# Up-projections with 512-column matmuls and an add, modulation sums spread from the gates on, merges interleaved

## The chip, the cores and the metric

One Trainium2 chip, of which one core runs the whole program as one launch. The metric is the device time in microseconds (us). TensorE is written PE (its weight loads PEld), VectorE DVE, ScalarE ACT, GpSimd POOL, SyncE SP.

## The reference

Two blocks of a transformer on 256 tokens of width 2048, all in float32, with 256 context tokens and 256 memory tokens. What bears on this change is the first block:

```
sh1, sc1, g1, sh2, sc2, g2 = split(silu(c) @ w_ada + b_ada, 6)      # c: one row of 2048; w_ada: 2048 x 12288
h = modulate(rms_norm(x, norm1_w), sh1, sc1)
... = split(h @ w_in)                            # gated linear attention, differential attention: ya, yb
g_a, g_b = split(sigmoid(h @ w_gate + b_gate))                        # 2048 x 4096
x = x + g1 * ((g_a * (ya @ w_proj_gla) + g_b * (yb @ w_proj_diff)) @ w_out)
h2 = modulate(rms_norm(x, norm2_w), sh2, sc2)
u = h2 @ w_up                                                         # 2048 x 11264
u = conv over tokens (3 taps, per feature) + conv_b;  gate, val = split(u)
x = x + g2 * ((silu(gate) * val) @ w_down)                            # 5632 x 2048
```

The second block (three kinds of attention over w_in_2, and w_out_2) follows, and a last norm.

## The kernel before

**Precision.** Every weight is float32 and is split into two float32r parts, hi and lo; so is every activation. A product is three matmuls: hi x a0, hi x a1, lo x a0 (`three`, line 678), where a0 and a1 are the two parts of the activation.

**The stream.** `Stream` (line 164) writes out by hand the order of all 857 weight chunks of up to 128 x 1024 words (512 KB). SP issues their transfers in that order (line 511) into raw slots: four of them all the time, six more early on, and three more from job gate7 to job uv1. A slot is free again when DVE has split its chunk (or summed it). There are three kinds of chunk: 645 are split (kind 0), 84 multiplied as they are (kind 1), 128 summed (kind 2). For a split chunk s, ACT rounds the raw words to hi (`round_chunk`, line 1337; it first waits for PE to have finished chunk s - 3, as there are three pairs of split buffers), DVE makes lo = raw - hi (`rest_chunk`, line 1912), and PE multiplies (`gemm_chunk`, line 639; all its matmuls stand at line 660). At step n of a job's loop ACT and DVE work on chunk n + 2 while PE is at about n; behind each chunk, each engine does one step of side work by a generator (`next(side)`).

**Jobs.** A job is one 512-column panel of weights, mostly 8 chunks of 2 rows of 128 (k) each. In order: gk, ga, gv, dk, dv, gq, gr, dq, then gate0 to gate7 (64 chunks, with the attention as side work, `mixers`), pg0 to pg3 and pd0 to pd3 (the two projections, 4 chunks each), out0 to out3, ug0, uv0, ug1, ... uv5 (up-projections for gate and value, i = 0 to 5), downa0 to downa3, ug6 to uv10, downb0 to downb3, and the second block. The two up jobs of one i are a group of 16 chunks.

**Modulation sums.** silu(c) @ w_ada is cut into 24 parts of 512 columns, 8 chunks each. Parts 0 to 7 are multiplied on PE, parts 8 to 23 summed on DVE: per chunk two multiply-adds of 128 x 512 (`sum_chunk`, line 1960; line 1973). `beside` (line 251) places these chunks at regular spacing beside the chunks of jobs: parts 8 to 15 beside gv0 to dv1, 16 to 19 beside pg0 to out3 (32 sums in 64 steps), 20 to 23 beside ug0 to uv5 (from step 14 on, one in 2.5). After a part's last sum PE folds it over the partitions into bank 5 (`ada_fold`, line 735; line 757, two matmuls in the records), and DVE adds it to the bias rows (`spread_keep`, line 1984; line 1991), which POOL has fetched (line 582).

**An up job.** `features` (line 695) keeps hi and lo as weights and moves 256 columns of activation; two feature tiles share a PSUM bank. ug uses banks 0 and 1, uv 2 and 3 (`BANKS`, line 138). When the job is done ACT writes the middle tap and the bias from PSUM to SBUF (`centre`, line 1687; line 1694), DVE adds the two outer taps from PSUM (`taps`, line 2341; lines 2352 and 2354) and frees the bank. Then ACT takes a tanh, and DVE gates (2372), multiplies (2375) and splits (1939, 1941). This is side work, set by r = chunk within the group (`hidden_units`, lines 1698 and 2362): for ug the middle tap on r = 8 and 9, the outer taps on 9 and 10; for uv those of r = 0 and 1, and 1 and 2, of the next group; gating, product and split on 3, 4 and 5.

**Merging.** After the steps of each pd job DVE merges both banks at once (lines 2281 to 2290): (1 + tanh) x bank, plus the pg half, then a split into hi and lo that out0 reads: four instructions per bank, between waits for PE's last product and for each other. Out jobs move the weights (512 columns) past activations (`tokens`, line 704); after each, DVE adds to x1 and ACT squares it.

Of the kernel before, what the change touches and what calls it, by code (L numbers as in the profile page):

```python
# [12 lines left out]
ALU = mybir.AluOpType  # L13
# [47 lines left out]
def shape_constants():  # L61
# [11 lines left out]
    def rotation(half):  # L73
# [48 lines left out]
       ("qn0", 2112, 384), ("qn1", 2496, 384), ("ks", 3200, 192), ("kvw", 3392, 460)]  # L122
O2_PAIRS = [6, 7, 4, 5, 0, 1, 2, 3]
# [16 lines left out]
for _names in (["gq", "gr0", "gr1", "dq0", "dq1"] + [f"{k}{n}" for k, c in (("gate", 8), ("pg", 4), ("pd", 4), ("out", 4))  # L140
                                                      for n in range(c)],
               [f"u{'gv'[v]}{i}" for i in range(KF // 4) for v in range(2)],
# [21 lines left out]
class Stream:  # L164
# [4 lines left out]
    def __init__(self):  # L169
# [5 lines left out]
        for a in range(8):  # L175
            for i in range(8):
                if (a, i) in KEYS_IN:
# [73 lines left out]
    def beside(self, jobs, ada, parts, num, den, first=0):  # L251
# [4 lines left out]
        at = {}  # L256
        for n, x in enumerate(todo):
            at.setdefault(first + n * num // den, []).append(x)
        for n, (name, c) in enumerate((name, c) for name, chunks in jobs for c in chunks):
            self.add(name, [c])  # L260
            s = self.counts[0] - 3
            for a, i in at.pop(n - 2, ()):
                self.sums_at.setdefault(s, []).append((a, i))
                self.add(f"ada{a}", [ada[a][i]], 2)
                if i == len(ada[a]) - 1:
                    self.fold_at[s + 2] = self.keep_at[s + 3] = a
        assert not at

    def before(self, name):


        tiles, turns = 0, [0] * 4
        for job in self.job:
# [6 lines left out]
            tiles += len(BANKS[job]) - 1  # L280

# [31 lines left out]
def build(nc, dram, out_dram, x_spill):  # L313
    st = Stream()
    ctx = ExitStack()
    with ctx:
# [313 lines left out]
        def _(pe):  # L630
            mm = nc.tensor.matmul
            turns = [0] * 4
# [6 lines left out]
            def gemm_chunk(job, q, products):  # L639
# [11 lines left out]
                for m in range(tiles):  # L651
                    key = todo[0][m][0]
                    b = key // 2
                    if first and turns[b] and key not in opened:
                        pe.wait_ge(S(f"bank_emptied{b}"), turns[b])
                    for k in range(kt):
                        _, out, pairs = todo[k][m]
                        for n, (lhsT, rhs) in enumerate(pairs):
                            end = final and k == kt - 1 and n == len(pairs) - 1
                            last = mm(out, lhsT, rhs, start=first and key not in opened, stop=end,  # L660
# [34 lines left out]
            def features(s, act, width=512, m=P):  # L695

                def products(k, hi, lo):
# [3 lines left out]
                            for n, c in enumerate(range(0, width, m))]  # L701
                return products
# [32 lines left out]
            def ada_fold(a):  # L735
# [15 lines left out]
                else:  # L751
# [1941 lines left out]
```

## Time and profile before

| what | before |
|---|---|
| median of 3 runs | 2309.18 us (2307.85 to 2311.18) |
| the profiled execution | 2309.0 us, of it span 2307.2 |
| granted TensorE clock, mean over the span | 0.994 |
| PE, DVE, ACT busy | 2235.6, 1486.6, 1026.8 us |
| read from HBM | 454.2 MB, 198 GB/s over the span |

The span goes from the first to the last instruction. Busy time is the union of an engine's instructions. Matmuls overlap in a pipe, so the mean duration of one is longer than the distance from one to the next. Clock 1.00 is 2.4 GHz, half of it 1.2. Job ends were found by counting the matmuls of line 660 in the timeline.

### The profile page before, as it was taken

What the parts mean: (1) busy time and instruction counts of PE and PEld (TensorE: products, weight loads), DVE (VectorE), ACT (ScalarE), POOL (GpSimd) and SP (SyncE); (2) the same over time, 40 slices, a digit from 0 to 9 for tenths busy, and PEclk for the clock granted to TensorE, in tenths of its full rate; (3) what the DMA queues carried; (4) which work ended last, traced back from release to release, by engine and by line L of the source; (5) the groups of instructions that cost most, each with busy time, mean ns of one, the idle gap of its engine ahead of it and who ended that gap; (6) DMA issues with size and microseconds to landing.
All of it is one profiled execution on the core that took longest, in us unless ns stands there. A gap on an engine that the chain in (4) does not pass through costs nothing.

```text
span 2307.2 us, 37356 instructions
## 1 busy us (share of the span) xinstructions
PE 2235.6 (97%) x15465; PEld 2007.1 (87%) x15465; DVE 1486.6 (64%) x2116; ACT 1026.8 (45%) x1410; POOL 52.7 (2%) x68
## 2 busy tenths in 40 slices
PE   5899999999999999999999999999999999999998
PEld 2577877999988999779999988999978998999986
DVE  2347866487576579777888854566675644576664
ACT  3134343354555633344444433444454434454443
POOL 3000000021000000000000000000000000000000
PEclk9999999999999999999999999999999999999999
DMA  9956766454444578866777655555555566534454
GB/s 364 379 163 208 250 191 216 132 148 137 139 135 129 186 248 287 284 236 203 229 245 258 226 190 192 183 183 183 183 178 194 171 189 200 171 129 137 129 199 148
DMA packets 249738, 458.75 MB, mean 199 GB/s; under 512 B 18995, under 2 KB 43889, under 8 KB 248160
## 3 DMA queue, kind: packets, MB, share of 16 engines
q1 hardware_dynamic: 246496, 442.47, 59.4%
q0 software_dynamic: 2496, 9.69, 1.2%
q10 hardware_dynamic: 576, 4.19, 0.5%
q8 instruction: 122, 2.00, 0.4%
q14 instruction: 48, 0.39, 0.0%
HBM read 454.20 MB, written 2.10 MB: 198 GB/s over the span
## 4 chain that ended last, share of the span: by engine, by line
PE 83%; DVE 7%; DMA 3%; DVEq 2%; ACT 2%; issue 1%; SPq 1%; ACTq 0%; POOLq 0%; POOL 0%
PE psum L660 74%; DVE fast L1919 2%; PE psum L637 2%; DVE sbuf L1973 1%; DMA sbuf<-in_w_ada 1%; DMA sbuf<-in_w_up 1%; ACT fast L1335 1%; PE psum L1169 1%; DVEq L1972 1%; PE psum L916 1%; PE psum L971 1%; DVE fast L1941 1%; PE psum L731 1%; PE psum L1199 1%; PE psum L990 1%
## 5 line engine op out<-in xcount | busy, mean ns | idle before, releaser
L660 PE MATMUL psum<-fast,fast 128*128 128x256 f32 (+1 forms) x13424 | 2028.1, 312 | 14.6 <-DVE fast L1919 12.4
L660 PEld LDWEIGHTS psum<-fast,fast 128*128 128x128 f32 x13424 | 1845.0, 190 | 186.6 <-issue 41.3
L1919 DVE TENSOR_TENSOR fast<-sbuf,fast 128x1024 fp32r<-128x1024 f32 (+5 forms) x685 | 784.1, 1153 | 661.9 <-ACT fast L1335 654.1
L1335 ACT ACTIVATE fast<-sbuf 128x1024 fp32r<-128x1024 f32 (+4 forms) x689 | 681.9, 997 | 1024.0 <-PE psum L660 882.8
L1973 DVE SCALAR_TENSOR_TENSOR sbuf<-sbuf,sbuf 128x512 f32<-128x512 f32 x210 | 157.9, 752 | 20.2 <-DMA sbuf<-in_w_ada 2.7
L1335 ACT ACTIVATE sbuf<-psum 128x512 f32<-128x512 f32 (+4 forms) x193 | 86.1, 469 | 93.6 <-PE psum L660 48.2
L637 PE MATMUL psum<-sbuf,sbuf 128*128 128x128 f32 (+2 forms) x349 | 59.2, 286 | 19.3 <-DMA sbuf<-in_consts 10.1
L637 PEld LDWEIGHTS psum<-sbuf,sbuf 128*128 128x128 f32 (+2 forms) x349 | 43.3, 147 | 30.1 <-DMA sbuf<-in_consts 10.1
L1941 DVE TENSOR_TENSOR fast<-sbuf,fast 128x512 fp32r<-128x512 f32 (+1 forms) x61 | 53.4, 876 | 4.9 <-issue 0.4
L1694 ACT ACTIVATE sbuf<-psum,sbuf 128x256 f32<-128x256 f32 x88 | 44.1, 551 | 0.0
L2354 DVE SCALAR_TENSOR_TENSOR sbuf<-psum,sbuf,sbuf 128x255 f32<-128x255 f32 x88 | 38.5, 479 | 3.3
L1526 ACT ACTIVATE sbuf<-psum,sbuf 128x512 f32<-128x512 f32 x32 | 22.0, 688 | 39.2 <-DVE sbuf L2173 38.3
L2352 DVE SCALAR_TENSOR_TENSOR sbuf<-psum,sbuf,sbuf 128x255 f32<-128x255 f32 x88 | 38.2, 476 | 0.0
L1939 DVE CAST fast<-sbuf 128x512 fp32r<-128x512 f32 (+1 forms) x61 | 31.5, 516 | 4.8 <-ACT sbuf L1401 1.6
L731 PE MATMUL psum<-sbuf 128*32 128x256 f32 x200 | 16.3, 436 | 15.1 <-DMA sbuf<-in_w_ada 15.1
L572 POOL TENSOR_TENSOR sbuf<-sbuf,sbuf 128x1024 f32<-128x1024 f32 x8 | 19.3, 2413 | 499.7 <-ACT sbuf L1335 442.9
L731 PE MATMUL psum<-sbuf,sbuf 128*32 128x256 f32 x312 | 25.1, 433 | 5.4 <-DMA sbuf<-in_w_ada 5.2
L1169 PE MATMUL psum<-sbuf 128*128 128x256 f32 (+1 forms) x112 | 25.6, 333 | 0.0
L731 PEld LDWEIGHTS psum<-sbuf 128*32 128x32 f32 x200 | 5.5, 117 | 22.4 <-DMA sbuf<-in_w_ada 11.8
L1973 DVE SCALAR_TENSOR_TENSOR sbuf<-sbuf,sbuf,sbuf 128x512 f32<-128x512 f32 x30 | 22.5, 752 | 2.5
L1953 DVE TENSOR_TENSOR sbuf<-psum,sbuf 128x8 f32<-128x8 f32 x8 | 1.3, 164 | 34.5 <-PE psum L747 34.5
L1660 ACT ACTIVATE sbuf<-sbuf 128x512 f32<-128x512 f32 x16 | 10.1, 632 | 29.7 <-DVE sbuf L2301 29.7
(265 smaller groups left out, 956.5 us busy)
## 6 DMA issues: line engine op xcount, KB each, us to landing
sbuf<-in_w_ada SPq DMA_DIRECT2D x192, 512.0 KB, 5.1
sbuf<-in_w_up SPq DMA_DIRECT2D x176, 512.0 KB, 4.6
sbuf<-in_w_in SPq DMA_DIRECT2D x154, 512.0 KB, 3.7
sbuf<-in_w_down SPq DMA_DIRECT2D x88, 512.0 KB, 3.9
sbuf<-in_w_gate SPq DMA_DIRECT2D x64, 512.0 KB, 3.6
sbuf<-in_w_out SPq DMA_DIRECT2D x64, 512.0 KB, 4.8
sbuf<-in_w_proj_gla SPq DMA_DIRECT2D x16, 512.0 KB, 4.7
sbuf<-in_w_proj_diff SPq DMA_DIRECT2D x16, 512.0 KB, 6.2
```

The costliest lines, as they stand in the source:

```text
L637: return nc.tensor.transpose(out, in_, C("ident", n)[:, 0:n])
L660: last = mm(out, lhsT, rhs, start=first and key not in opened, stop=end, skip_group_check=True)
L731: last = mm(bank(ROWS_BANK[a], 0, T)[r, :], csil[:, k, :], w[:, j, T * h:T * h + T], start=k < 2, stop=k >= 14, skip_group_check=True)
L1169: last = mm(out, lhsT, rhs, start=k == 0, stop=k == len(terms) - 1)
L1335: return A(out, in_, ACT.Copy, scale=scale)
L1694: last = A(ftap[s][:, m, :], src[:, m % 2 * T:(m % 2 + 1) * T], ACT.Identity, bias=V("conv_b", f), scale=V("conv_w", 2 * KF + f))
L1919: last = tt(lo, raw, hi.bitcast(F32), ALU.subtract)
L1939: v.tensor_copy(hi, x)
L1941: return tt(lo, x, hi.bitcast(F32), ALU.subtract)
L1973: last = stt(sums, w[:, j, :], csil[:, k, 0:1], sums, ALU.mult, ALU.add)
L2352: last = stt(y[:, 1:T], u[:, 0:T - 1], w, y[:, 1:T], ALU.mult, ALU.add)
L2354: last = stt(y[:, 0:T - 1], u[:, 1:T], w, y[:, 0:T - 1], ALU.mult, ALU.add)
```

## The change

Up jobs: a feature tile gets a bank of its own (ug banks 0 to 3, uv 4 to 7). One matmul of 512 columns makes hi x a0 in its first half and hi x a1 in its second, one of 256 adds lo x a0 to the first half. ACT copies the second halves to SBUF, DVE adds them to the first halves in PSUM, then taps follow as before, one r later. Sums: 16 of parts 16 and 17 go beside the gate jobs, 16 beside pg to out, 32 beside ug0 to uv5 at chosen steps; folds of parts 16 to 23 get steps of their own. Merges become side work, one bank behind each of the first two splits of the next job. The semaphores of the second block's compression become two counters.

```diff
+UP_SUMS = [16 * i + r for i in range(6) for r in (6, 7, 9, 12, 13, 15)][:32]
+for _i in range(KF // 4):
+    BANKS[f"ug{_i}"], BANKS[f"uv{_i}"] = (0, 1, 2, 3), (4, 5, 6, 7)
...
-                     ("dv0", panel("w_in", 5152, 512)), ("dv1", panel("w_in", 5664, 512))], ada, range(8, 16), 2, 3)
+                     ("dv0", panel("w_in", 5152, 512)), ("dv1", panel("w_in", 5664, 512))], ada, range(8, 16), [n * 2 // 3 for n in range(64)])
...
-        for n in range(8):
-            self.add(f"gate{n}", panel("w_gate", 512 * n, 512))
+        self.beside([(f"gate{n}", panel("w_gate", 512 * n, 512)) for n in range(8)], ada, (16, 17),
+                    [1 + 15 * n // 4 for n in range(16)], {})
...
-                    + [(f"out{n}", panel("w_out", 512 * n, 512)) for n in range(4)], ada, range(16, 20), 15, 8)
+                    + [(f"out{n}", panel("w_out", 512 * n, 512)) for n in range(4)], ada, (18, 19),
+                    [6 + 2 * n for n in range(8)] + [31 + 3 * n for n in range(8)], {4: 16, 8: 17, 24: 18, 56: 19})
...
-        self.beside(ups[:KFA // 2], ada, range(20, 24), 5, 2, 14)
+        self.beside(ups[:KFA // 2], ada, range(20, 24), UP_SUMS, {36: 20, 52: 21, 68: 22, 100: 23})
...
+        for step, a in (folds or {}).items():
+            self.fold_at[base + step] = self.keep_at[base + step + 1] = a
...
                     if first and turns[b] and key not in opened:
-                        pe.wait_ge(S(f"bank_emptied{b}"), turns[b])
+                        if b == 5 and 20 in st.folded_before(st.nth[g]):
+                            pe.wait_ge(S("g2_kept"), len(st.folded_before(st.nth[g])))
+                        if b < 4:
+                            pe.wait_ge(S(f"bank_emptied{b}"), turns[b])
+                        else:
+                            pe.wait_ge(S("value_banks_emptied"), 4 * (turns[b] - 1) + b - 3)
...
+            def wide(first, act):
+
+                def products(k, hi, lo):
+                    return [(2 * b, cut(bank(b), 2, T),
+                             [(hi[:, m * P:(m + 1) * P], act[:, :, k, :]),
+                              (lo[:, m * P:(m + 1) * P], act[:, 0, k, :], bank(b, 0, T))])
+                            for m, b in enumerate(range(first, first + 4))]
+                return products
...
+                    if turns[5]:
+                        pe.wait_ge(S("value_banks_emptied"), 4 * (turns[5] - 1) + 2)
                     last = mm(bank(5), C("ones"), sums, start=True, stop=True)
...
-                    gemm(f"u{'gv'[v]}{i}", features(v, hL), norm2_chunk if (i, v) == (0, 0) else None)
+                    if (i, v) == (0, 1):
+                        pe.wait_ge(S("units_read"), 8)
+                    gemm(f"u{'gv'[v]}{i}", wide(4 * v, XR[:, 0, :, :, :]), norm2_chunk if (i, v) == (0, 0) else None)
...
+            def copy_halves(s, i):
...
+                for b in range(2):
+                    filled(f"u{'gv'[s]}{i}", 2 * b)
+                    filled(f"u{'gv'[s]}{i}", 2 * b + 1)
+                    copy(ftap[s][:, 2 * b:2 * b + 2, :], cut(banks(4 * s + 2 * b), 2, 2, T)[:, :, 1, :]
+                         ).then_inc(S("halves_copied"), 1)
...
-            for n in range(4):
-                steps(f"pd{n}")
+            def merges(n):
                 for b in range(2):
...
                     split_values(XR[:, 0, 0, f:f + 2, :], XR[:, 0, 1, f:f + 2, :], ptmp[b]).then_inc(S("merged"), 1)
+                    yield
+
+            for n in range(4):
+                steps(f"pd{n}")
+                side = merges(n)
...
+            def halves(s, i):
+
+                for b in range(2):
+                    dve.wait_ge(S("halves_copied"), 4 * i + 2 * s + b + 1)
+                    pair = cut(banks(4 * s + 2 * b), 2, 2, T)
+                    tt(pair[:, :, 0, :], pair[:, :, 0, :], ftap[s][:, 2 * b:2 * b + 2, :], ALU.add).then_inc(S("halves_added"), 1)
...
-                    if r in (9, 10):
-                        taps(0, i, r - 9)
-                    if i > first and r in (1, 2):
-                        taps(1, i - 1, r - 1)
+                    if r == 8:
+                        halves(0, i)
+                    if r in (10, 11):
+                        taps(0, i, r - 10)
+                    if i > first and r == 0:
+                        halves(1, i - 1)
+                    if i > first and r in (2, 3):
+                        taps(1, i - 1, r - 2)
```

ACT copies halves on r = 8 and 0 and writes the middle taps on r = 9 and 10, and 1 and 2.

## Rows read from the trace of the kernel before

**Rows 1.** The page, section 1: busy us, share of the span, instructions.

```profile
PE 2235.6 (97%) x15465; PEld 2007.1 (87%) x15465; DVE 1486.6 (64%) x2116; ACT 1026.8 (45%) x1410; POOL 52.7 (2%) x68
```

**Rows 2.** The stretches (gates; pd; out; first up jobs; later ones).

```profile
core 0: us, PE busy (x) PEld busy (x) DVE busy (x) ACT busy (x) POOL busy (x), PEclk, DMA share, GB/s
...
584.30:822.90 238.60, 238.60 (x1762) 215.03 (x1762) 143.94 (x210) 136.52 (x208) 2.03 (x4) 1.00 0.48 153
...
868.10:919.80 51.70, 48.57 (x389) 46.97 (x389) 47.60 (x61) 16.98 (x16) 1.11 (x2) 1.00 0.82 280
919.80:1016.60 96.80, 91.75 (x388) 73.14 (x386) 73.78 (x86) 37.52 (x44) 1.05 (x2) 0.98 0.83 289
...
1050.70:1309.10 258.40, 257.55 (x2121) 255.02 (x2120) 211.83 (x264) 118.54 (x138) 0.00 (x0) 1.00 0.74 238
...
1442.20:1672.60 230.40, 230.40 (x1922) 230.40 (x1921) 146.86 (x172) 105.91 (x121) 0.00 (x0) 1.00 0.58 183
```

**Rows 3.** Groups by form, PE, 1470 to 1640 us: count | busy us, mean ns | idle.

```profile
L660 PE MATMUL psum<-fast,fast 128*128 128x256 f32 x1419 | 170.4, 283 | 0.0
```

**Rows 4.** The same view inside dk1, 303.5 to 318.5 us.

```profile
L660 PE MATMUL psum<-fast,fast 128*128 128x512 f32 x68 | 15.6, 390 | 0.0
```

**Rows 5.** The same view in downa, 1345 to 1440 us.

```profile
L660 PE MATMUL psum<-fast,fast 128*128 128x512 f32 x413 | 95.6, 394 | 0.0
```

**Rows 6.** The same view in pg, 826 to 868 us.

```profile
L660 PE MATMUL psum<-fast,fast 128*128 128x256 f32 x358 | 42.3, 280 | 0.0
```

**Rows 7.** Groups by form, ACT, 1838 to 2300 us: a copy out of PSUM.

```profile
L1335 ACT ACTIVATE sbuf<-psum 128x512 f32<-128x512 f32 x22 | 13.1, 596 | 10.4 <-PE psum L660 10.3
```

**Rows 8.** Groups by form, ACT, first up jobs (1050.7 to 1309.1 us).

```profile
L1335 ACT ACTIVATE fast<-sbuf 128x1024 fp32r<-128x1024 f32 x88 | 93.3, 1060 | 140.0 <-PE psum L660 74.3 <-DMA sbuf<-in_w_up 62.3 <-DMA sbuf<-in_w_down 3.5
```

**Rows 9.** Groups by form, DVE, the same stretch.

```profile
L1919 DVE TENSOR_TENSOR fast<-sbuf,fast 128x1024 fp32r<-128x1024 f32 x88 | 106.8, 1223 | 37.6 <-ACT fast L1335 34.6 <-issue 0.4
L1973 DVE SCALAR_TENSOR_TENSOR sbuf<-sbuf,sbuf 128x512 f32<-128x512 f32 x55 | 41.4, 752 | 5.5 <-DMA sbuf<-in_w_ada 1.1
L2354 DVE SCALAR_TENSOR_TENSOR sbuf<-psum,sbuf,sbuf 128x255 f32<-128x255 f32 x44 | 19.2, 479 | 1.6
...
L2372 DVE SCALAR_TENSOR_TENSOR sbuf<-sbuf,sbuf 128x1024 f32<-128x1024 f32 x5 | 6.1, 1220 | 0.0
...
L1939 DVE CAST fast<-sbuf 128x1024 fp32r<-128x1024 f32 x5 | 3.5, 695 | 0.5
L1991 DVE TENSOR_TENSOR sbuf<-sbuf,psum 128x512 f32<-128x512 f32 x4 | 2.7, 680 | 0.0
L1970 DVE TENSOR_SCALAR sbuf<-sbuf 128x512 f32<-128x512 f32 x3 | 1.4, 481 | 0.0
```

**Rows 10.** Groups by form, PE, whole span: the folds.

```profile
L757 PE MATMUL psum<-sbuf,sbuf 128*128 128x512 f32 x16 | 8.2, 591 | 0.0
```

**Rows 11.** Waits of SP's queue, first up jobs: us, times, longest.

```profile
SPq L519 <- DVE fast L1919: 170.9, 86, 3.3
```

**Rows 12.** Waits of DVE, gate jobs (584.3 to 822.9 us).

```profile
DVE fast L1919 <- ACT fast L1335: 88.0, 50, 5.1
```

**Rows 13.** Timeline of PE, pd and out: [idle before <- releaser].

```profile
886.46 11.77 PE L660 MATMUL psum<-fast,fast 128*128 128x256 f32 x96 [0.28 <-DVE fast L1919]
899.66 11.78 PE L660 MATMUL psum<-fast,fast 128*128 128x256 f32 x96 [1.43 <-DVE fast L1919]
912.86 3.14 PE L660 MATMUL psum<-fast,fast 128*128 128x256 f32 x24 [1.42 <-DVE fast L1919]
...
928.33 23.64 PE L660 MATMUL psum<-fast,fast 128*128 128x512 f32 x96 [3.15 <-DVE fast L1919]
953.69 11.17 PE L660 MATMUL psum<-fast,fast 128*128 128x512 f32 x48 [1.71 <-DVE fast L1919]
```

**Rows 14.** Timeline of DVE around the end of pd1.

```profile
893.09 0.68 DVE L2286 SCALAR_TENSOR_TENSOR sbuf<-sbuf,psum 128x512 f32<-128x512 f32 x1
...
898.39 1.22 DVE L1919 TENSOR_TENSOR fast<-sbuf,fast 128x1024 fp32r<-128x1024 f32 x1
```

More of the change, by code:

```diff
@@ L122 @@
        ("qn0", 2112, 384), ("qn1", 2496, 384), ("ks", 3200, 192), ("kvw", 3392, 460)]
+UP_SUMS = [16 * i + r for i in range(6) for r in (6, 7, 9, 12, 13, 15)][:32]
+COMPRESSION_MULTIPLIED = {"folded": 1, "projected": 2}
+COMPRESSION_VALUES = {"blocks_ready": 1, "bounded": 2, "hidden": 3, "done": 4}
 O2_PAIRS = [6, 7, 4, 5, 0, 1, 2, 3]
@@ L249, in add, with beside @@
             self.counts[kind] += 1
-    def beside(self, jobs, ada, parts, num, den, first=0):
+    def beside(self, jobs, ada, parts, steps, folds=None):
         todo = [(a, i) for a in parts for i in range(len(ada[a]))]
-        at = {}
-        for n, x in enumerate(todo):
-            at.setdefault(first + n * num // den, []).append(x)
+        at, base = {}, self.counts[0]
+        for x, step in zip(todo, steps, strict=True):
+            at.setdefault(step, []).append(x)
+        for step, a in (folds or {}).items():
+            self.fold_at[base + step] = self.keep_at[base + step + 1] = a
         for n, (name, c) in enumerate((name, c) for name, chunks in jobs for c in chunks):
@@ L264, in beside @@
                 self.add(f"ada{a}", [ada[a][i]], 2)
-                if i == len(ada[a]) - 1:
+                if folds is None and i == len(ada[a]) - 1:
                     self.fold_at[s + 2] = self.keep_at[s + 3] = a
@@ L269, in before @@
     def before(self, name):
-        tiles, turns = 0, [0] * 4
+        tiles, turns = 0, [0] * 8
         for job in self.job:
@@ L280, in before, with folded_before @@
             tiles += len(BANKS[job]) - 1
+    def folded_before(self, s):
+        return [a for step, a in self.fold_at.items() if a >= 20 and step < s]
     def landed(self, g):
@@ L631, in _ @@
             mm = nc.tensor.matmul
-            turns = [0] * 4
+            turns = [0] * 8
             side = iter(())
@@ L654, in gemm_chunk @@
                     if first and turns[b] and key not in opened:
-                        pe.wait_ge(S(f"bank_emptied{b}"), turns[b])
+                        if b == 5 and 20 in st.folded_before(st.nth[g]):
[4 more added lines that the diff above has]
+                            pe.wait_ge(S("value_banks_emptied"), 4 * (turns[b] - 1) + b - 3)
                     for k in range(kt):
                         _, out, pairs = todo[k][m]
-                        for n, (lhsT, rhs) in enumerate(pairs):
+                        for n, (lhsT, rhs, *part) in enumerate(pairs):
                             end = final and k == kt - 1 and n == len(pairs) - 1
-                            last = mm(out, lhsT, rhs, start=first and key not in opened, stop=end,
+                            last = mm(part[0] if part else out, lhsT, rhs, start=first and key not in opened, stop=end,
                                       skip_group_check=True)
@@ L1238, in second_block @@
                             mm(bank(4, 16 * m, NCMP)[0:96, :], hrow[:, 96 * m:96 * m + 96], hsel, start=True, stop=True)
-                        mm(bank(5, 0, NCMP), hrow[:, 192:320], hsel, start=True, stop=True).then_inc(S("cmp_folded"), 1)
+                        mm(bank(5, 0, NCMP), hrow[:, 192:320], hsel, start=True, stop=True).then_inc(S("compression_multiplied"), 1)
                     if step == 48:
-                        pe.wait_ge(S("cmp_hidden"), 1)
+                        pe.wait_ge(S("compression_values"), COMPRESSION_VALUES["hidden"])
                         for m, n in ((0, P), (1, 64)):
@@ L1706, in hidden_units @@
                         A(fsig, ftap[0], ACT.Tanh, scale=0.5).then_inc(S("ffn_tanh"), 1)
-                    if i > first and r in (0, 1):
-                        centre(1, i - 1, r)
+                    if i > first and r == 0:
+                        copy_halves(1, i - 1)
+                    if i > first and r in (1, 2):
+                        centre(1, i - 1, r - 1)
                     yield
@@ L2482, in blocks @@
                                   ALU.add)
-                last.then_inc(S("cmp_blocks_ready"), 1)
+                last.then_inc(S("compression_values"), 1)
             def two(flat):
```

41 lines of the change are left out of this document (21 added, 20 removed).

## The prediction, made before the changed kernel was run

> **What bounds the kernel now.** I read the busy line of the page first [rows 1]: PE is busy for 97% of 2307.2 us, DVE for 64%, ACT for 45%. The table of stretches says where PE is not full [rows 2]: it is full in the gate jobs and in the later up jobs (1442.2 to 1672.6), and lacks 3.1 us in the pd jobs (868.1 to 919.8), 5.0 us in the out jobs (919.8 to 1016.6) and 0.9 us in the first up jobs (1050.7 to 1309.1). Only there does another engine set the time; elsewhere a change pays only if PE's own work shrinks. DVE is nearly full in pd (47.6 of 51.7 us), 76% in out, 82% in the first up jobs and 60% in the gate jobs.
>
> **The change, part by part. 1: the up jobs on PE.** A (chunk row k, feature tile) takes three 256-column matmuls now and one of 512 and one of 256 after: the columns stay 768, one matmul goes. Pace is read where PE has no idle time: busy less one mean duration, over count less one. The later up jobs give (170.4 - 0.28)/1418 = 120.0 ns for 256 columns [rows 3], so 360.0 ns for three. For 512 columns the nearest row is dk1, which too holds the weights and streams two separate stretches: (15.6 - 0.39)/67 = 227.0 ns [rows 4]. No row mixes the widths; I add them: 227.0 + 120.0 = 347.0, 13.0 ns less. There are 22 jobs x 8 chunks x 2 rows x 4 tiles = 1408 pairs: **-18.3 us**. Bounds: the dearest undisturbed 512 columns, in downa, take (95.6 - 0.39)/412 = 231.1 ns [rows 5], which leaves 8.9 ns a pair, -12.5 us; the cheapest 256 columns, in pg, take (42.3 - 0.28)/357 = 117.7 ns [rows 6], which makes it 15.3 ns, -21.5 us.
>
> The page "TensorE: Matmul & The Clock Gate" of the Trainium skill, section "Back-to-back issue gap", gives columns/2.4 + about 2.5 ns for a warm matmul; by it a removed matmul is worth 2.5 ns and the part 1408 x 2.5 = 3.5 us. The trace disagrees: 120.0 and 227.0 ns stand 13 ns above the columns at 2.4 GHz, so I keep 13.0.
>
> **2: what the second half of the bank costs ACT and DVE.** In a group of 16 chunks (ug and uv of one i) ACT makes 4 copies of 512 columns out of PSUM, 0.6 us each [rows 7]: 2.4 us on an engine that idles 140 us of these 258.4 [rows 8]. It waits for nothing new there, since the chunk rounded just before already waited for the same last product. DVE makes 4 adds of 128x512. No row shows DVE writing PSUM; reading it, a 512-column add takes 0.68 us [rows 9], the value I take. The bounds are 0.48 us, a 512-column tensor_scalar on SBUF [rows 9], and 1.22 us, the split of twice the size [rows 9]. So 2.7 us a group (1.9 to 4.9).
>
> Does that stay hidden? DVE's work in a group, from [rows 9]: 16 splits at 1.21 (19.4), 16 taps at 0.44 (7.0), three passes of 1024 at 1.22 and a cast of 0.70 (4.4), one keep of 0.68; the sums are two instructions of 0.75 each, 6.4 a group now (9.6), 6 after (9.0). Now 41.1 us against 16 x 2.88 + a fold of 1.0 (8.2 us in 8 folds [rows 10]) = 47.1 of PE; after, with the adds, 43.2 against 16 x 2.776 + 1.0 = 45.4. **DVE's share goes from 87% to 95%**: still below PE. Step by step (r is the chunk within a group) the sums lie on r = 6, 7, 9, 12, 13 and 15, the adds on 0 and 8, the taps on 2, 3, 10 and 11, the gating on 3 to 5. Against 2.78 us of PE a step, r = 2 has 3.0, r = 3 4.2, r = 5 3.1, r = 10 and 11 3.0; the arrears peak near 2 us and shrink at r = 1 and 14. DVE may be late by 3.3 us before PE waits: three pairs of split buffers let it split a chunk two ahead (5.55 us), less 1.06 of rounding [rows 8] and 1.21 of split. So no wait on paper.
>
> The transfers are as tight: after uv1 four raw slots serve chunks and sums, ACT waited 62.3 us for w_up in these jobs [rows 8] and SP 170.9 us for DVE's splits to free a slot [rows 11]. A group uses 22 slots after, 22.4 now, in 45.4 instead of 47.1 us. Now PE loses 258.4 - 88 chunks x 2.88 - 4 folds x 1.0 = 1.0 us; I take 3 us after, **+2.0** (bounds -1 and +9, the first twelve jobs losing what part 1 gave them).
>
> The waits added to PE are met early: uv0 waits for ACT's eight norm2 units, the last read at chunk 4 of ug0; ug0 needs four free banks instead of two, but the norm ahead of it needs all of out anyway; uv's banks are freed on r = 3, a fold takes bank 5 on r = 4 and DVE reads it on r = 5, the next uv job opens it on r = 8. Behind such a wait queue all of PE's matmuls, and everybody waits for those; it costs only if DVE is late by a whole chunk more.
>
> **3: 16 sums into the gate jobs.** They cost DVE 16 x 1.5 = 24 us there; DVE waited 88.0 us in that stretch for rounding, 50 times, 1.8 us each [rows 12], and PE for nothing [rows 2]. A chunk takes 3.7 us there, so the 16 more transfers (64 to 80) raise 153 GB/s to about 190, which the up jobs' 238 covers. But a sum stands ahead of DVE's part of the attention step, on which ACT's exp and a later PE step hang: **+0.3** (0 to +3). Folds keep their number; those of parts 16 and 17 move to pg, where their bias rows, which POOL asks for inside the gate jobs, are there, and that of 23 to downa.
>
> **4: pd and out.** The timeline of PE shows the five waits for splits [rows 13]: 0.28, 1.43, 1.42, 3.15 and 1.71 = 8.0 us. Their cause is on DVE's timeline [rows 14]: after pd1's last split come two merges, 893.09 to 898.39, 5.3 us without a split, so PE starves at 899.66. The new generator puts one merge (2.65 us) behind each of the next two splits. The sums that fill DVE between them thin out: 23 of the 32 lay in pd and out, 11 remain, 18 us less work. A step of split, sum and merge (1.2 + 1.5 + 2.65 = 5.35 us, only step 20) exceeds a 2.88 us chunk by 2.5, within 3.3. The merge waits for no product any more, as the split before it already did; pd2 and out0 get their banks two steps later but in time. The 3.15 us wait also halved the clock for a while: the granted clock is 0.98 over these 96.8 us, 0.02 x 96.8 = 1.9 us [rows 2], which comes back too. Of 9.9 us I keep back 1.4, since the split after a row addition of out still hangs on ACT's squares: **-8.5** (-10 to -4).
>
> Semaphores merged into counters cost nothing: each keeps one producer in the same order.
>
> **Sum.** The profiled execution took 2309.0 us (span 2307.2 plus 1.8 around it), 0.2 under the median shown. 2309.0 - 18.3 + 2.0 + 0.3 - 8.5 = **2284.5 us**.
>
> **The rivals.** (a) DVE and the four slots become the bound in the first twelve up jobs: at 95%, and at 100% if the PSUM adds take their upper bound; bursts of sums at r = 6 to 15 and 62.3 us of waits for w_up. These jobs keep their old pace, 768 pairs x 13.0 = 10 us lost instead of 2.0: 2292.5. Against it: 1.0 us lost at 87%, and better placing.
> (b) The 512-column matmul runs at downa's 231.1 ns: 5.8 us less gain, 2290.5. For: out and downa differ in this without a cause I can see; against: dk1, nearest in form, has 227.0.
> (c) The pd and out waits only move, as merges meet a sum at step 20 and lie between those of 31 and 34: 8.5 us stay, 2293.
> (d) Fewer matmuls buy nothing: a 512-column matmul of two stretches pays its start twice, 240 + 120 ns, and 18.3 us stay: 2303. Dk1 speaks against it. By the rule of the Trainium skill's page "TensorE: Matmul & The Clock Gate" cited above, 14.8 of the 18.3 us would be missing and the time 2299.5.
> (e) Slower than before: each of the 20 sums behind only four slots (steps 32 to 95) makes the next w_up chunk land late by more than the lead of 3.3 us hides. If each cost PE 1.9 us, that is 38 us in place of 2.0: 2320.5; it turns the sign from 1.3 us a sum on. Against it: 24 sums in the same steps cost 1.0 us in all.
> (f) The change doesn't do what it says, an add falling on a sum's step: by the tables above it does.
>
> **How the numbers follow.** Forecast 0.53 (its own range 2277 to 2291), (a) 0.17, (b) 0.11, (c) 0.08, (d) 0.04, (e) 0.03, several mishaps together or none of these 0.04. All but (d) in part, (e) and a share of the last are faster by more than 0.2% (4.6 us, about what a measurement of this kernel can tell from no change): faster 0.94, same 0.03, slower 0.03. The range holds the forecast with its bounds and (a) to (c), and leaves out (d) and (e): 2274 to 2297.
>
> **What would show it right or wrong.** In a later up job 8 chunks take 64 x 347 ns = 22.2 us in place of 23.04, and the stretch 1442.2 to 1672.6 shrinks from 230.4 by 9.1 us: that is part 1 alone. The add shows 0.68 us; in the first up jobs PE's waits stay under 4 us though DVE's share passes 90%. PE's waits in pd and out fall below 2 us and the clock there to no dip; the gate jobs stay at 238 to 242 us. Up jobs still at 23 us would break the largest term, waits of 5 us or more for splits in ug2 to uv4 the second.

## The result, and the profile after

| | us | ratio to before, 95% interval |
|---|---|---|
| before, median of 7 runs | 2309.16 (2307.85 to 2311.18) | |
| changed, median of 7 runs | 2302.65 (2300.52 to 2309.68) | 0.9975 (0.9964 to 0.9985) |
| changed, the profiled execution | 2301.42, span 2299.2 | |

The change makes the kernel 6.5 us faster; the prediction had 24.5 (its four terms together). The busy line of the page after, against [rows 1]:

```profile
PE 2226.7 (97%) x14057; PEld 1931.0 (84%) x14057; DVE 1511.2 (66%) x2160; ACT 1048.1 (46%) x1454; POOL 52.1 (2%) x68
```

PE has 1408 matmuls fewer, as many as there are pairs, but only 8.9 us less busy time, 6.3 ns a pair. The table of stretches, columns as in [rows 2]; in order the gates, pd, out, ug0's end to uv5, ug6 to uv10, downb:

```profile
584.10:827.00 242.90, 239.29 (x1762) 215.06 (x1761) 165.86 (x242) 135.93 (x208) 1.48 (x4) 1.00 0.55 184
873.90:921.30 47.40, 47.21 (x387) 46.53 (x387) 39.49 (x50) 16.99 (x16) 1.11 (x2) 1.00 0.74 258
921.30:1010.10 88.80, 88.63 (x386) 71.86 (x385) 62.48 (x69) 37.64 (x44) 1.05 (x2) 1.00 0.78 266
1043.80:1300.50 256.70, 252.15 (x1416) 216.43 (x1415) 222.51 (x283) 128.93 (x160) 0.00 (x0) 1.00 0.74 239
1434.50:1660.60 226.10, 226.10 (x1281) 196.05 (x1280) 156.90 (x190) 115.27 (x139) 0.00 (x0) 1.00 0.60 186
1660.60:1778.90 118.30, 115.25 (x514) 93.58 (x514) 76.76 (x93) 58.72 (x82) 3.53 (x6) 1.00 0.57 185
```

Against [rows 2]: pd and out are now full (0.2 us of PE idle each, before 3.1 and 5.0). The gates, full before, lack 3.6 us. The first up jobs lack 4.6 us, before 0.9. The later up jobs are full and 4.3 us shorter, where 9.1 was forecast.

Durations from the end of one job to the next, counted as before, with the four kernels that divide the change (below); us:

```
              before  after    e14    e15    e16    e11
gates          238.6  242.9  238.6  243.0  240.5  240.5
pg              45.2   46.9   45.2   46.9   46.9   46.9
pd              51.7   47.4   51.6   47.4   47.4   47.4
out             96.9   88.8   96.8   88.9   88.8   88.8
ug0 to uv1     103.1  101.5  102.6  103.0  103.2   99.9
ug2 to uv5     189.3  188.8  190.2  186.9  186.9  181.6
downa          133.1  134.0  134.0  134.0  134.0  134.0
ug6 to uv10    230.4  226.1  226.1  230.4  230.4  222.9
downb          116.6  118.3  119.9  116.6  115.0  116.4
block 2 to z1  369.7  371.5  371.0  369.6  369.7  371.1
```

Two folds (0.86 us each) moved into pg and one from ug2 to uv5 into downa; that is all that changed in these two. "Block 2 to z1" begins after vm.

### The profile page after: what moved, and what is told of

Same layout as the page of the kernel before. It is cut to its first block, busy times and chain, and to the rows that moved or that the text cites. A ratio compares the mean times of both kernels' runs of the same rounds, so it can differ in the third digit from the quotient of the medians.

```text
span 2299.2 us, 34661 instructions
## 1 busy us (share of the span) xinstructions
PE 2226.7 (97%) x14057; PEld 1931.0 (84%) x14057; DVE 1511.2 (66%) x2160; ACT 1048.1 (46%) x1454; POOL 52.1 (2%) x68
## 4 chain that ended last, share of the span: by engine, by line
PE 78%; DVE 8%; DMA 4%; DVEq 3%; ACT 3%; issue 2%; SPq 1%; ACTq 0%; POOLq 0%; POOL 0%
PE psum L675 70%; DVE fast L1959 3%; ACT fast L1363 2%; DVE sbuf L2013 2%; PE psum L647 2%; DMA sbuf<-in_w_ada 2%; DMA sbuf<-in_w_up 2%; PE psum L1197 1%; PE psum L755 1%; PE psum L942 1%; DVEq L2012 1%; DVEq L2212 1%; PE psum L1227 1%; SPq L529 1%; DMA sbuf<-in_w_in 1%
## 5 line engine op out<-in xcount | busy, mean ns | idle before, releaser
L675 PE MATMUL psum<-fast,fast 128*128 128x512 f32 (+2 forms) x12016 | 2017.1, 328 | 10.9 <-DVE fast L1959 9.1
L675 PEld LDWEIGHTS psum<-fast,fast 128*128 128x128 f32 (+1 forms) x12016 | 1767.8, 189 | 248.3 <-issue 34.1
L2013 DVE SCALAR_TENSOR_TENSOR sbuf<-sbuf,sbuf 128x512 f32<-128x512 f32 x218 | 163.8, 751 | 19.3 <-DMA sbuf<-in_w_ada 1.2
L1363 ACT ACTIVATE sbuf<-psum 128x512 f32<-128x512 f32 (+4 forms) x237 | 109.5, 490 | 91.3 <-PE psum L675 47.5
L2390 DVE TENSOR_TENSOR psum<-psum,sbuf 128x512 f32<-128x512 f32 x44 | 28.4, 691 | 0.0
L755 PEld LDWEIGHTS psum<-sbuf,sbuf 128*32 128x32 f32 x312 | 8.2, 116 | 19.0 <-DMA sbuf<-in_w_ada 14.3
```

What stands on the lines that cost most here:

```text
L675: last = mm(part[0] if part else out, lhsT, rhs, start=first and key not in opened, stop=end, skip_group_check=True)
L755: last = mm(bank(ROWS_BANK[a], 0, T)[r, :], csil[:, k, :], w[:, j, T * h:T * h + T], start=k < 2, stop=k >= 14, skip_group_check=True)
L1363: return A(out, in_, ACT.Copy, scale=scale)
L2013: last = stt(sums, w[:, j, :], csil[:, k, 0:1], sums, ALU.mult, ALU.add)
```

## The experiments

Single runs stand beside a run of before on the same chip: 2307.96 us beside e1, e2, e3 and e5, 2307.73 beside e4, e6, e7 and e8, and a median of 2309.66 (9 runs) beside e9 and e10. Ratios have an interval.

**Which half carries the gain?** `e14_up_jobs_alone` takes the changed kernel and undoes sums and merges; `e15_sums_and_merges` puts those two into the kernel before.

The edit of e14 (that of e15 is the part of the change's own diff that bears on sums and merges):

```diff
-        self.beside([(f"gate{n}", panel("w_gate", 512 * n, 512)) for n in range(8)], ada, (16, 17),
-                    [1 + 15 * n // 4 for n in range(16)], {})
+        for n in range(8):
+            self.add(f"gate{n}", panel("w_gate", 512 * n, 512))
...
-                    + [(f"out{n}", panel("w_out", 512 * n, 512)) for n in range(4)], ada, (18, 19),
-                    [6 + 2 * n for n in range(8)] + [31 + 3 * n for n in range(8)], {4: 16, 8: 17, 24: 18, 56: 19})
+                    + [(f"out{n}", panel("w_out", 512 * n, 512)) for n in range(4)], ada, range(16, 20),
+                    [n * 15 // 8 for n in range(32)], {15: 16, 30: 17, 45: 18, 60: 19})
...
-        self.beside(ups[:KFA // 2], ada, range(20, 24), UP_SUMS, {36: 20, 52: 21, 68: 22, 100: 23})
+        self.beside(ups[:KFA // 2], ada, range(20, 24), [14 + 5 * n // 2 for n in range(32)], {36: 20, 53: 21, 84: 22, 100: 23})
...
-            def merges(n):
+            for n in range(4):
+                steps(f"pd{n}")
```

> Of the change only the up jobs (512 + 256 columns, copies and adds); sums at their old places (folds of 20 to 23 a few steps later), merges in blocks. By the prediction: 2309.2 - 18.3 + 2.0 = 2293. Theory A (the later up jobs gain 4.3 us, the first ones nothing for want of slots, and downb gives 2 to 3 us of it back): 2305 to 2311.

> Of the change only the sums and the merges; up jobs as before. By the prediction: 2309.2 + 0.3 - 8.5 = 2301. Theory A (pg, pd and out gain 10.6 us, the gate jobs lose 4.3, the first up jobs as before): 2302 to 2304. Theory B (the bunched sums also slow the first up jobs at their old pace): 2305 or more.

Measured: e14 2313.74 us (10 runs), 1.0018 of before (1.0008 to 1.0027); e15 2301.93 (6 runs), 0.9969 (0.9958 to 0.9981). **Alone, the up jobs make the kernel slower by 4.6 us, past even theory A's 2311; sums and merges alone are all of the gain** (theory A, with 7.2 us where 5 to 7 were expected). On top of sums and merges the up jobs cost 0.7 us (2302.65 to 2301.93). The table says where: e14 gains 4.3 us in ug6 to uv10, half a microsecond in ug0 to uv1, loses 0.9 in ug2 to uv5 though a fold has left them, and gives 3.3 back in downb and 1.3 in the second block. Of the 3.3 us about half is clock: the granted clock over downb is 0.99 in e14 and 1.00 in before and after, and downb takes 119.9 us there and 118.3 in after. The profiled execution of e14, 2311.87 us, lies 1.9 under its median, so the table shows only a part of the 4.6. The bunched sums do not hurt up jobs at their old pace: in e15 PE has no wait in the first ones, and ug2 to uv5 take 186.9 us. With the new up jobs, in after, they take 188.8.

**What a pair costs.** `e1_widths_in_runs` issues a chunk's eight 512-column matmuls first and then its eight of 256, `e8_widths_in_twos` two of each at a time, `e7_one_more` leaves the order and adds one useless matmul in four places.

In the up jobs, e1 and then e8, and e7 for four jobs:

```diff
+                if job[0] == "u" and job[1] in "gv":
+                    for n in range(2):
+                        for m in range(tiles):
...
+                            for k in range(kt):
+                                _, out, pairs = todo[k][m]
+                                lhsT, rhs, *part = pairs[n]
...
+                    tiles = 0
```

```diff
-                    for k in range(kt):
+                    two = job[0] == "u" and job[1] in "gv"
+                    for k, n in [(k, n) for n in range(2) for k in range(kt)] if two else [
+                            (k, n) for k in range(kt) for n in range(len(todo[k][m][2]))]:
                         _, out, pairs = todo[k][m]
-                        for n, (lhsT, rhs, *part) in enumerate(pairs):
+                        for lhsT, rhs, *part in (pairs[n],):
```

```diff
+                extra = {"ug6": 64, "ug7": 128, "ug8": 192, "ug9": 256}.get(job, 0)
+                if q == 5 and extra:
+                    pe.wait_ge(S("value_banks_emptied"), 4 * turns[6])
+                    mm(bank(6, 0, extra), hi[:, 0, 0:P], XR[:, 0, 0, 0, 0:extra], start=True, stop=True)
```

> The changed kernel, but in a chunk of an up job the eight 512-column matmuls come first and the eight 256-column ones behind them, where now the widths alternate. Theory A, the change of width costs: in the changed kernel a pair takes 353 ns where the two widths by themselves take 227 and 120; with two changes of width a chunk instead of sixteen a later up job falls from 22.61 us to 22.2 to 22.3 and the ten later jobs with it from 226.1 to 222 or 223. Theory B, the operands cost (both halves of the first block's activations streamed past hi and lo): the order changes nothing, the ten jobs stay at 225.5 to 226.5.

> The changed kernel with one more, useless matmul (64, 128, 192 and 256 columns) ahead of chunk 5 of ug6, ug7, ug8 and ug9, as a kick to PE's rhythm. Theory A (an up job has two lasting rhythms, 346.7 and 353.3 ns a pair, and what came before decides which one it falls into): at least one of the stretches between the kicks runs at 22.19 us a job instead of 22.61. Theory B (the rhythm goes with place and operands, and the extra slots changed it in another way): every job stays at 22.61, plus 0.05 to 0.15 for the kick itself.

> The changed kernel with the order of the matmuls within a feature tile and chunk turned from 512, 256, 512, 256 to 512, 512, 256, 256. Theory A (each change of width costs the same): halfway between alternating (22.61 us a job) and runs of eight (22.35), about 22.5, and the ten later up jobs 225. Theory B (a rhythm that locks): 22.19 or 22.61 in most jobs, not between.

ACT rounds a chunk as soon as PE is done with an older one, so where ACT waits for PE the starts of its roundings give PE's time for a chunk (8 pairs). ACT's timeline in uv6 of the changed kernel:

```profile
1468.46 1.06 ACT L1363 ACTIVATE fast<-sbuf 128x1024 fp32r<-128x1024 f32 x1 [1.77 <-PE psum L675]
...
1474.11 1.06 ACT L1363 ACTIVATE fast<-sbuf 128x1024 fp32r<-128x1024 f32 x1 [1.77 <-PE psum L675]
1476.94 1.06 ACT L1363 ACTIVATE fast<-sbuf 128x1024 fp32r<-128x1024 f32 x1 [1.77 <-PE psum L675]
1479.76 1.06 ACT L1363 ACTIVATE fast<-sbuf 128x1024 fp32r<-128x1024 f32 x1 [1.76 <-PE psum L675]
```

(1479.76 - 1468.46)/4 = 2.825 us, 353 ns a pair; the whole job, 22.61 us, gives 22.61/64 = 353.3. The same view of e7, in uv6 behind the kick in ug6, and in ug7 around the next:

```profile
1466.91 1.06 ACT L1367 ACTIVATE fast<-sbuf 128x1024 fp32r<-128x1024 f32 x1 [1.71 <-PE psum L679]
...
1475.23 1.06 ACT L1367 ACTIVATE fast<-sbuf 128x1024 fp32r<-128x1024 f32 x1 [1.71 <-PE psum L679]
1478.00 1.06 ACT L1367 ACTIVATE fast<-sbuf 128x1024 fp32r<-128x1024 f32 x1 [1.71 <-PE psum L679]
...
1491.87 1.06 ACT L1367 ACTIVATE fast<-sbuf 128x1024 fp32r<-128x1024 f32 x1 [1.71 <-PE psum L679]
1494.81 1.06 ACT L1367 ACTIVATE fast<-sbuf 128x1024 fp32r<-128x1024 f32 x1 [1.88 <-PE psum L679]
1497.64 1.06 ACT L1367 ACTIVATE fast<-sbuf 128x1024 fp32r<-128x1024 f32 x1 [1.77 <-PE psum L679]
```

Now a chunk takes (1478.00 - 1466.91)/4 = 2.77 us; the second kick lies in the step of 2.94, and from there on it is 2.83 again. uv6 took 22.19 us, the jobs behind ug7 22.61 again. So the same instructions have two lasting rhythms, and one matmul ahead of them can switch them: theory A. It need not: the kicks of 192 and 256 columns, in ug8 and ug9, cost 0.1 us each and left the slow rhythm as it was. The distances from one matmul's start to the next, in ns:

```
after, uv6:  512 to 256: 235, 232, 241   256 to 512: 114, 118, 120          353.3 a pair
e7, uv6:     512 to 256: 230, 230, 230   256 to 512: 117, 117, 116          346.7
e8, uv6:     512 to 512: 233   to 256: 231, 236   to 256: 113, 116   to 512: 112, 119   348.3
e1, uv6:     512 to 512: 226 to 236, mean 230.6   256 to 256: 113 to 120    349.2
```

e8 ran every undisturbed job in 22.29 us: neither of its theories, as that is quicker than A's 22.5 and lies between B's 22.19 and 22.61. e1 came to 22.35, between its theories, nearer to A (later up jobs 224.0 us). Their times: e1 2300.01, e7 2305.09, e8 2296.58. The quick rhythm is worth 0.42 us a job (22.61 to 22.19); why PE falls into one or the other was not found.

**The first up jobs.** `e3_slots_to_uv4` keeps the three extra raw slots up to uv4; `e12_slots_again` is the same, timed; `e10_slots_before` does it to the kernel before; `e13_sums_even` puts the sums back at even distances.

The edit of e3, e12 and e10, then that of e13:

```diff
-         ("gate7", "uv1", [18080, 19104, 21152], ("diff_pv_done", 8))]
+         ("gate7", "uv4", [18080, 19104, 21152], ("diff_pv_done", 8))]
```

```diff
-        self.beside(ups[:KFA // 2], ada, range(20, 24), UP_SUMS, {36: 20, 52: 21, 68: 22, 100: 23})
+        self.beside(ups[:KFA // 2], ada, range(20, 24), [14 + 5 * n // 2 for n in range(32)], {36: 20, 53: 21, 84: 22, 100: 23})
```

> The changed kernel, but the three extra raw slots serve until uv4 instead of uv1. Theory A, the four slots (transfers late behind them) make PE wait for splits in ug3 to uv5: its waits for splits in the first up jobs fall from 4.5 us to under 1.5 and the first up jobs shorten by about 3 us, while ACT's waits for w_up (62 us before the change) fall to a fraction. Theory B, DVE's work itself (95% of PE's time) is the bound: ACT's waits for w_up fall too, but PE's waits for splits stay at 3.5 us or more.

> The changed kernel with the extra slots until uv4 once more, now timed against before: if the transfers cost the changed kernel 7 us in ug2 to uv5, the median is 2294 to 2297 and the ratio to before 0.994; if e3 was one lucky run, 2299 or more.

> The kernel before, with the three extra raw slots kept until uv4 as in e3. Theory A (the slots became the bound only with the quicker up jobs and the bunched sums): ug2 to uv5 shrinks by at most 1 us from 189.3 us and the time by at most 2. Theory B (the slots bound those jobs before the change too): it shrinks by 3 us or more.

> The changed kernel with the 32 sums of the first up jobs at even distances again (from step 14 on, one in 2.5, as before the change). Theory A (the bunched places, r = 6 to 15, overrun the four slots): ug2 to uv5 shrinks by 4 us or more from 188.8 us. Theory B (the quicker jobs need more transfers than four slots carry, wherever the sums stand): it stays within 2 us.

The waits of the changed kernel in the first up jobs (us in total, times, longest), of PE, ACT and SP's queue:

```profile
PE psum L675 <- DVE fast L1959: 4.5, 6, 1.0
...
ACT fast L1363 <- DMA sbuf<-in_w_up: 54.7, 24, 5.8
...
SPq L529 <- DVE fast L1959: 166.9, 86, 3.9
SPq L529 <- DVE sbuf L2013: 46.4, 31, 8.6
```

and the same of e3:

```profile
PE psum L675 <- DVE fast L1959: 0.6, 1, 0.6
...
ACT fast L1363 <- DMA sbuf<-in_w_up: 9.0, 2, 5.4
...
SPq L529 <- DVE fast L1959: 165.2, 86, 4.8
SPq L529 <- DVE sbuf L2013: 38.3, 30, 2.4
```

PE's releaser is the split, but the split is late because the words are: with more slots ACT waits 9.0 us for w_up instead of 54.7, and PE's waits go. (SP's wait of 8.6 us stands at the end of uv1, between 1100 and 1112 us, where seven slots become four; it says nothing of ug2 to uv5.) ug2 to uv5 takes 181.6 us in e3 and 181.3 in e12, 7.2 less than after in e3: 3.9 are waits (4.5 to 0.6), and six of the jobs fell into the quick rhythm (6 x 0.42 = 2.5). That is theory A of e3, with 7.2 us where about 3 were expected; e3 took 2295.59 us. e12's median is 2293.11 (5 runs), 0.9931 (0.9917 to 0.9945), a little under the range expected. e10, 2307.63, gains 0.8 us there: before the change the slots cost next to nothing (theory A). e13 has 191.9 us there, 3 worse, and 2306.2 in all (0.9986, 0.9977 to 0.9996): theory A (4 us shorter) is out, and theory B (within 2 us) is nearer, though the jobs grew by 3. **Four slots feed the old up jobs and not the new ones; the bunched sums help.** Whether the new jobs ask too much by their pace or by the adds, which come ahead of splits on DVE and so keep slots from coming free, was not separated; e8, whose jobs are quicker still, waits 2.7 us in ug2 to uv5, where after, e2, e6, e7 and e9 wait 3.1 to 5.5, which speaks against the pace alone.

**The gates.** `e2_sums_behind_side`: behind each split DVE does its attention step first and then the sum.

```diff
-                steps(f"gate{n}")
+                for g in st.job[f"gate{n}"]:
+                    rest_chunk(st.nth[g] + 2)
+                    next(side, None)
+                    modulation(st.nth[g])
```

> The changed kernel, but in the gate jobs DVE does its side work (the attention step) first and the modulation sum of that chunk behind it. Theory A, the sum delays DVE's maximum, ACT's exponential behind it and so PE's next scores: PE's waits in the gate jobs (3.6 us now) fall under 0.5 us and the stretch returns from 242.9 us to about 239. Theory B, DVE has too little time left or the transfers of the sums hold up the weights: the waits stay near 3.6 us or move to the splits, the stretch stays over 241.5.

In the gates before ACT's exp waited for DVE's row maximum:

```profile
ACT sbuf L1526 <- DVE sbuf L2173: 38.3, 16, 3.4
```

In the changed kernel, with what PE waits for:

```profile
ACT sbuf L1554 <- DVE sbuf L2213: 58.0, 16, 5.0
...
PE psum L997 <- ACT sbuf L1554: 2.7, 3, 1.5
PE psum L647 <- DVE sbuf L2224: 0.9, 2, 0.5
```

In e2:

```profile
PE psum L997 <- ACT sbuf L1554: 1.2, 1, 1.2
PE psum L647 <- DVE sbuf L2224: 0.4, 1, 0.4
```

The same 16 waits grew by 20 us, their longest from 3.4 to 5.0, and PE's attention step (L997) stands behind the exp. With the sums behind, the gates take 240.4 instead of 242.9: theory A for 2.5 of 4.3 us, though its limit of 0.5 us of waits was missed. The 1.6 us of waits that are left are for the same two instructions; what else the sums delay there stays open. e2 as a whole, 2301.26, moved little: downb and qn0 were 1.6 and 3.8 us longer.

**pd and out.** `e5_merges_alone` puts the interleaved merges into the kernel before; `e6_merges_in_blocks` takes them out of the changed kernel; `e4_sums_back` puts the sums of parts 16 to 19 back beside pg to out (the first two edits of e14).

The edit of e5; e6 has it the other way round:

```diff
-            for n in range(4):
-                steps(f"pd{n}")
+            def merges(n):
                 for b in range(2):
...
+                    yield
+
+            for n in range(4):
+                steps(f"pd{n}")
+                side = merges(n)
```

> The kernel before with one edit: the merges of the pd jobs as side work, one bank behind each of the next two splits; the sums stay where they were. The changed kernel gains 10.6 us from pg0 to out3. Theory A, the block of two merges is the cause: most of the waits (6 to 8 of 8.0 us) and the clock dip go, 7 to 10 us. Theory B, the density of the sums is the cause: less than 4 us go and PE still waits for splits in pd and out.

> The changed kernel with the merges of pd back in one block behind each job; sums stay thin. Theory A (what freed pd and out is the thinner sums alone): pd and out stay at 136 to 139 us and the time within 3 us of the changed kernel's. Theory B (thin sums and interleaved merges are both needed): pd and out return to 142 or more, PE waits there 5 us or more.

> The changed kernel with the 16 sums of the gate jobs put back beside pg to out (32 sums there, in 64 steps); merges stay interleaved. Theory A (the sums in the gate jobs delay the attention's side work): the gate jobs return from 242.9 to 238.6 us. Theory B (the loss there has another cause): they stay above 242. For pd and out: if interleaving the merges needs the thinner sums, pg+pd+out go from 183.1 back to about 194 and the sum is 2307 to 2309; if interleaving alone were enough, they stay near 184 and the time is 2298.

PE's waits in pd and out of the changed kernel, of e6, e5 and e4:

```profile
PE psum L675 <- DVE fast L1959: 0.2, 1, 0.2
```

```profile
PE psum L675 <- DVE fast L1959: 2.4, 3, 1.9
```

```profile
PE psum L660 <- DVE fast L1919: 7.4, 7, 2.5
```

```profile
PE psum L675 <- DVE fast L1959: 7.9, 7, 2.5
```

pd and out together, us: dense sums 148.6 in blocks and 149.3 interleaved (e5; 148.6 in e4), thin sums 140.6 in blocks (e6) and 136.2 interleaved. Interleaving alone is worth nothing. Thinning is worth 8.0, of which 1.7 is the two folds that went to pg. Interleaving on top of it is worth 4.4, of which some 1.7 is clock: over out (92.6 us in e6) the granted clock is 0.98 in e6 and 1.00 in the changed kernel. e6 lies between its theories. e4 confirms the gates too, 238.6 without the sums, but at 2313.24 it is slower than before: the up jobs alone again. Times of the others: e5 2308.45, e6 2307.36.

**downb.** `e9_mem_rows_later` moves DVE's scaling of the memory rows, side work of the second block, by three chunks.

```diff
                 rsqrt_wait()
+                for _ in range(3):
+                    yield
                 for n in range(4):
...
-                    yield
-                for _ in range(3):
                     yield
```

> The changed kernel with DVE's scaling of the memory rows (side work at the end of downb0 and the start of downb1) three chunks later. Theory A (what downb lost against before is that DVE's scaling stands ahead of the row addition of downb0, ACT's squares wait for that, and the rounding stands behind the squares): PE's wait of 2.6 us in downb goes below 1 and downb shrinks from 118.3 by 1.5 to 3 us. Theory B (the row addition and the squares alone make PE wait): the wait stays above 2 us, or comes back at another chunk, and downb stays within 1 us.

DVE's timeline in the changed kernel around the end of downb0 (2364 the scaling, 2343 and 2345 the row addition), then ACT's and PE's there:

```profile
1688.35 0.88 DVE L2364 TENSOR_SCALAR sbuf<-sbuf,sbuf 128x512 f32<-128x512 f32 x2
1689.14 1.22 DVE L1959 TENSOR_TENSOR fast<-sbuf,fast 128x1024 fp32r<-128x1024 f32 x1
1690.28 0.88 DVE L2364 TENSOR_SCALAR sbuf<-sbuf,sbuf 128x512 f32<-128x512 f32 x2
1691.07 0.69 DVE L2343 SCALAR_TENSOR_TENSOR sbuf<-psum,sbuf 128x512 f32<-128x512 f32 x1
...
1692.57 0.63 ACT L1688 ACTIVATE sbuf<-sbuf 128x512 f32<-128x512 f32 x1 [4.45 <-DVE sbuf L2345]
...
1694.59 2.93 ACT L1363 ACTIVATE fast<-sbuf 128x1024 fp32r<-128x1024 f32 x3
...
1688.49 5.82 PE L675 MATMUL psum<-fast,fast 128*128 128x512 f32 x24 [0.17 <-DVE fast L1959]
1696.94 8.59 PE L675 MATMUL psum<-fast,fast 128*128 128x512 f32 x36 [2.63 <-DVE fast L1959]
```

The scaling, the addition, ACT's squares, the next rounding and PE's start at 1696.94 follow on each other. PE's timeline at the same place in the kernel before:

```profile
1695.80 10.09 PE L660 MATMUL psum<-fast,fast 128*128 128x512 f32 x43
1707.58 6.74 PE L660 MATMUL psum<-fast,fast 128*128 128x512 f32 x28 [1.68 <-DVE fast L1919]
```

PE comes to this wait 11.6 us earlier than before (1705.89 to 1694.31) and leaves it 10.6 earlier (1707.58 to 1696.94): a microsecond of the gain stays here. In e9 PE's longest wait is 1.1 us:

```profile
PE psum L675 <- DVE fast L1959: 1.2, 2, 1.1
```

downb took 116.4 instead of 118.3, the whole 2297.08: theory A, its limit of 1 us for the wait just missed.

**All together.** `e11_slots_twos_side_mem` is the changed kernel with the edits of e3, e8, e2 and e9; `e16_all_but_up_jobs` is e15 with those of e3, e2 and e9, and the old up jobs.

> The changed kernel with four edits together: extra slots until uv4, widths in twos, sums behind the side work in the gate jobs, memory rows three chunks later. If the four losses are separate, their gains add: from 2302.65, -7.1 (slots), -4.1 + 0.8 (widths in twos), -2.4 (gates), -2.6 (memory rows) = 2287 us, 2285 to 2290. If part of each is given back by the second block's transfers, 2291 to 2295.

> Sums and merges as in the changed kernel, with e11's edits that are possible there (extra slots until uv4, sums behind the side work in the gate jobs, memory rows later), but the up jobs as before the change: 22 jobs at 23.04 us. Theory A (the up jobs pay once their way is clear): e11 with 22.29 us a job is 22 x 0.75 = 16 us ahead, less what folds and the split's end leave, so 2297 to 2301 here. Theory B (the edits alone made e11's gain): within 4 us of e11's 2285.

e11: 2285.44 us (4 runs, 2285.22 to 2285.77), 0.9899 of before (0.9885 to 0.9912); e16: 2297.3 (4 runs), 0.9943 (0.9926 to 0.9959). e11 beats both kernels, and the losses were separate: their gains add to within 2 us. With the way clear, the up jobs (widths in twos) are worth 11.9 us by the medians (10 by the ratios, as e11 and e16 ran on different chips), instead of costing 4.6 alone.

## Why the prediction was wrong

1. **Part 1, the failed step that weighs most.** "No row mixes the widths; I add them: 227.0 + 120.0". The mixture has a rhythm of its own: 353.3 ns, which leaves 6.7 of the 13.0 ns, and 1408 x 6.7 = 9.4 us of the 18.3. In uv6 the next matmul starts 235.9 ns after one of 512 columns, on the mean, and 117.3 after one of 256: the term of 227.0 was too low. Not even the bound (-12.5) held it, as it too was a sum of rows of one width. 346.7 exists, but the later up jobs of the changed kernel did not fall into it.
   The sign that the later up jobs shrink by 9.1 us was a slip besides: they have 640 pairs, and 640 x 13.0 = 8.3.
   The Trainium skill, "TensorE: Matmul & The Clock Gate", section "Back-to-back issue gap", gives columns/2.4 + 2.5 ns for a warm matmul by itself; an estimate from it is about 2.5 ns for a removed matmul. The runs disagree with that too: 6.7, 11.7 (e8) and 13.3 ns (e7).
2. **Part 2, mis-sized, and for another reason than DVE.** +2.0 was taken. Twelve jobs have 768 x 6.7 = 5.1 us to gain; they gained 2.1, of which 0.86 is the fold that left, so 3.9 us are lost, as PE's waits say (4.5 for 0.7). The waits lie between the 4 and the 5 us that the prediction had named as signs. That is rival (a)'s mechanism, in its half of the slots: DVE is busy for 222.5 of 256.7 us, 87%, not 95% (the same count gave 87% for before, where [rows 2] has 211.83 of 258.4, 82%), and the add took what was assumed (0.68):

```profile
L2390 DVE TENSOR_TENSOR psum<-psum,sbuf 128x512 f32<-128x512 f32 x22 | 14.2, 691 | 0.0
```

3. **Part 3, the right mechanism, mis-sized.** "A sum stands ahead of DVE's part of the attention step, on which ACT's exp and a later PE step hang" is what e2 and e4 show; the term was +0.3 (0 to +3), it measured +4.3. DVE's 88.0 us of waiting [rows 12] did take up most of the 24 us, as it fell to 67.9; but room on DVE does not help where a sum stands ahead of a link of the attention's chain from DVE over ACT to PE. Behind that link (e2) the sums cost 1.8.
4. **Part 4, a little past its bound, the reason incomplete.** -8.5 (-10 to -4) was taken; pg, pd and out, between which the folds moved, gave 193.8 - 183.1 = 10.7 us. But the block of two merges, named as the cause, is worth nothing by itself; without the folds, the thinner sums gave 6.3, and only then did interleaving give 4.4.
5. **Two terms were missing.** downb lost 1.7 us: PE's idle time there grew from 1.7 to 3.05, most of it in a wait that was already there (1.68 to 2.63), and e9 takes it away; the second block lost 1.8, of which 1.25 in qn0, where PE waits for a transfer of the compression weights. The latter was not tried, and stays open. "Where a stall goes, what is late next" was asked of pd and out only, not of the end of the up jobs.

In sum, from the table: up jobs 2.1 + 4.3, less downb and second block 3.5, sums and merges 10.7 - 4.3, less the fold in downa 0.9, make 8.4 of the 8.0 us between the two spans; the rest is in stretches that the change does not touch.

That the kernel came out faster, as forecast, is owed to part 4 alone, not to the largest term: e14, the up jobs alone, is slower.

Rival (b) names the term that failed, a dearer 512-column matmul, and with 231.1 ns has nearly half of what it was dearer by. (c) and (e) did not come. Of (d) half is true, as half of part 1 stayed away; that a matmul of two stretches pays its start twice is not shown. The sign that was to show part 1 right or wrong spoke: a later up job takes 22.6 us, not 22.2.

## What to carry to other kernels

Price a mixture of instructions from a row that has the mixture; a sum of two pure rhythms can miss by half of what is to be gained. Before PE is made quicker, ask of each stretch what would be late next (slots, a side chain), as its gain is kept only where nothing waits behind it, and test each half of a change alone: here one half carried it all, and the other became worth 11.9 us only after its own matmuls were put in another order and three small edits were made elsewhere. An engine that idles as a link of a chain has room for other work behind its link, not ahead of it.

## What the hardware showed unexpectedly

The same matmuls ran at 346.7 or 353.3 ns a pair for job after job; one extra matmul, or a wait, could switch them. The changed kernel's own trace has both: behind the folds in ug2, ug3 and ug4 its chunks take 2.77 us, and a wait in uv3 and in uv4 puts them back to 2.83; the wait in uv5 does the opposite.

The same 2.63 us wait in downb cost differently from run to run. The changed kernel's profile has 36 matmuls in 8.59 us behind it, and the granted clock stays at 1.00. PE's timeline and the clock of e8 there (third number from the end):

```profile
1690.14 10.16 PE L677 MATMUL psum<-fast,fast 128*128 128x512 f32 x36 [2.63 <-DVE fast L1961]
```

```profile
1690.50:1701.50 11.00, 11.00 (x44) 8.86 (x43) 5.90 (x8) 3.45 (x5) 0.00 (x0) 0.84 0.61 194
```

There the clock is 0.84 over 11 us, so part of them ran at the lower level, 1.2 GHz, and the wait costs 1.6 us more. e3's profile has downb in 118.3 us like the changed kernel's, those of e1, e2, e4, e6, e7, e8, e13 and e14 in 119.9, and e12's in 121.1, with the same wait ahead. e11, whose wait is 1.1 us, spreads over 0.6 us in four runs, the changed kernel over 9; that this is the reason was not tried.
